# Experts in interleaved pairs: both experts' first products ahead of their third ones

### Which function is being tuned?

```python
D_MODEL = 1024; SEQ = 256; DEPTH = 2
N_EXPERTS = 16; TOP_K = 2; D_EXPERT = 512

def expert_block(args):
    xb, e = args
    h = jax.nn.silu(xb @ w1[e]) * (xb @ w3[e])
    return h @ w2[e]
...
    contrib = out_buf[dest] * gate_sorted.astype(u.dtype)[:, None]
    out = jnp.zeros((n_tok, d), u.dtype).at[tok_sorted].add(contrib)
```

### What was edited?

Two experts of a pair are worked through together. TensorE's order becomes: w1 and w3 of the first, w1 of the second, the transposes of the first's hidden rows, w3 of the second, w2 of the first, the transposes of the second, the sum into the output, the picks' transposes (once per pair now), w2 of the second. Blocks beyond an expert's first run in a loop of their own, ahead of the pair for its first expert and behind it for its second. The first expert's tokens have a buffer of their own (xe_second is the second buffer), filled within the pair before. The residual rows move into the first pair. Matrices are loaded in the order in which they were before, but the places are released in the new order of reading, so three arrangements of the places follow each other. The next layer's first two loads wait for w1 and w3 of the last expert.

```diff
-FIRST_PLACES = ((FIRST_KEPT, 0, 1), (2, 3, 4), (5, SEVENTH_KEPT, 0), (1, 2, 3))
-PLACES = ((4, 5, 0), (1, 2, 3))
+FIRST_PLACES = ((FIRST_KEPT, 2, 3), (0, 1, 4), (5, SEVENTH_KEPT, 2), (0, 1, 3))
+PLACES = (((4, 5, 0), (1, 2, 3)), ((4, 5, 1), (2, 0, 3)), ((4, 5, 2), (0, 1, 3)))
+FIRST_STREAM = ((2, 0, 1), (3, 0, 2), (0, 1, 0), (1, 1, 1), (4, 1, 2), (5, 2, 0))
+STREAM = ((0, 0), (0, 1), (0, 2), (1, 0), (1, 1), (1, 2))
+RELEASES = ((0, 0), (0, 1), (1, 0), (1, 1), (0, 2), (1, 2))
+def places_of(pair):
+    return FIRST_PLACES[2 * pair:2 * pair + 2] if pair < 2 else PLACES[(pair - 2) % len(PLACES)]
...
+        xe_second = sb("xe_second", [P, KD, BLOCK])
...
-                        if u == 0:
+                        if u == 2:
                             sp.wait_ge(y_ready, sp.snap(before_last))
                         else:
-                            sp.wait_ge((h1_ready, h3_ready, y_ready)[u - 1], sp.snap(done))
+                            sp.wait_ge({0: h1_ready, 1: h3_ready, 3: y_ready}[u], sp.snap(done))
...
-                for n, s in zip(range(1, RING + 1), range(RING)):
+                for s, e, i in FIRST_STREAM:
                     mixer_left(s, None)
-                    matrix(n // 3, n % 3, s)
+                    matrix(e, i, s)
                 filled(sp, l, ("gather", 1, KD // 2 - 1))
                 sp.dma_start(kept_seventh, w3_v[l, 2]).then_inc(kept_seventh_in, 16)
                 sp.wait_ge(blocks_ready, l + 1)
                 alone(sp)
-                expert_done(0)
...
+                pair_done(0)
+                once_read(0, 1)
+                matrix(2, 2, 2)
+                once_read(1, 0)
+                matrix(3, 0, 0)
+                once_read(1, 1)
+                matrix(3, 1, 1)
+                once_read(0, 2)
                 matrix(3, 2, 3)
-                once_read(2)
+                once_read(1, 2)
                 matrix(4, 0, 4)
-                expert_done(2)
-                once_read(0)
+                pair_done(1)
+                once_read(0, 0)
                 matrix(4, 1, 5)
...
+                for read, (q, i) in zip(RELEASES[2:], STREAM[2:]):
+                    once_read(*read)
+                    matrix(4 + q, i, places_of(2)[q][i])
+                for pair in range(3, MOE_PAIRS):
+                    pair_done(pair - 1)
+                    for read, (q, i) in zip(RELEASES, STREAM):
+                        once_read(*read)
+                        assert places_of(pair)[q][i] == places_of(pair - 1)[read[0]][read[1]]
+                        matrix(2 * pair + q, i, places_of(pair)[q][i])
+                pair_done(MOE_PAIRS - 1)
+                sp.reg_mov(before_last, sp.snap(first_done))
...
-                def expert(pair, q):
...
+                def silu_of(b):
+                    act.wait_ge(hid_ready, b)
+                    act.wait_ge(h1_ready, b + 1)
+                    nc.scalar.activation(silu_e, ps_h1[:, 0:T], ACT.Silu).then_inc(silu_ready, 1)
+                def turned_of(b):
+                    act.wait_ge(turn_ready, b + 1)
+                    nc.scalar.activation(turned[:, 0:2 * P], ps_turn[:, 0:2 * P], ACT.Copy).then_inc(turned_ready, 1)
+                def rows_of(b, q, split_count):
+                    act.wait_ge(y_split, split_count)
+                    act.wait_ge(y_ready, b + 1)
+                    for h in range(2):
+                        nc.scalar.activation(y_two[q * BLOCK:(q + 1) * BLOCK, h * HALF:(h + 1) * HALF],
+                                             ps_y[h * BLOCK:(h + 1) * BLOCK, :], ACT.Copy).then_inc(y_copied, 1)
+                def turned_late(b, after, split_count):
+                    act.wait_ge(y_ready, b + 1)
+                    turned_of(after)
+                    rows_of(b, 0, split_count)
+                    rows_of(after, 1, split_count)
+                def further(pair, q):
+                    n = act.value_load(blocks_i[0:1, bass.ds(2 * pair + q, 1)], min_val=1, max_val=T // BLOCK)
+                    alone(act)
+                    with act.If(n > 1):
+                        with act.Fori(1, n):
+                            b = act.snap(n_blk)
+                            split_count = act.snap(3 * act.snap(n_unit) - 2)
+                            silu_of(b)
+                            turned_of(b)
+                            rows_of(b, q, split_count)
+                            act.reg_add(n_blk, n_blk, 1)
+                            act.reg_add(n_unit, n_unit, 1)
+                def two_experts(pair):
+                    further(pair, 0)
+                    b = act.snap(n_blk)
+                    after = act.snap(b + 1)
+                    split_count = act.snap(3 * act.snap(n_unit) - 2)
+                    silu_of(b)
+                    silu_of(after)
+                    turned_of(b)
+                    turned_late(b, after, split_count)
+                    act.reg_add(n_blk, n_blk, 2)
+                    act.reg_add(n_unit, n_unit, 1)
+                    further(pair, 1)
                 with act.Fori(0, MOE_PAIRS) as pair:
-                    for q in range(2):
-                        expert(pair, q)
+                    two_experts(pair)
...
-                def split_y(b, gated_count, hi_count):
-                    dve.wait_ge(gates_summed, b)
+                def split_y(b, u, gated_count, hi_count):
+                    dve.wait_ge(gates_summed, u)
                     dve.wait_ge(y_copied, 2 * b)
                     v.scalar_tensor_tensor(out=y_gated, in0=y_two, scalar=slot_gate[:, 0:1], in1=gate_row[:, 1, :],
                                            op0=ALU.mult, op1=ALU.mult).then_inc(y_split, 1)
@@ -1386,62 +1440,115 @@
                     dve.wait_ge(y_split, hi_count)
                     v.tensor_tensor(y_parts[1][:], y_gated, y_parts[0][:], ALU.subtract).then_inc(y_split, 1)
-                def expert(pair, q, loaded=None):
+                def first_tokens(first):
+                    at_s = nc.s_assert_within(first + 0, 0, SLOTS)
+                    v.tensor_copy(xes[0], sorted_ch[:, :, bass.ds(at_s, BLOCK)]).then_inc(xe_first_ready, 1)
+                def tokens_of(b, first, i=0):
+                    dve.wait_ge(h3_ready, b)
+                    at_s = nc.s_assert_within(first + i * BLOCK, 0, SLOTS)
+                    v.tensor_copy(xes[1], sorted_ch[:, :, bass.ds(at_s, BLOCK)]).then_inc(xe_ready, 1)
+                def rows_picked(pos, e, q):
+                    for t in range(TT):
+                        pos_c = small(pos)[:, t, bass.ds(e, 1)]
+                        g_c = small(G)[:, t, bass.ds(e, 1)]
+                        ins = v.tensor_scalar(pick[:, t, q * BLOCK:(q + 1) * BLOCK], iota[:, 0:BLOCK],
+                                              pos_c, g_c, ALU.is_equal, ALU.mult)
+                    return ins
+                def hidden_of(b):
+                    dve.wait_ge(turn_ready, b)
+                    dve.wait_ge(silu_ready, b + 1)
+                    dve.wait_ge(h3_ready, b + 1)
+                    v.tensor_tensor(hid, ps_h3[:, 0:T], silu_e, ALU.mult).then_inc(hid_ready, 1)
+                def gates_of(u):
+                    dve.wait_ge(pick_turned, u)
+                    v.tensor_reduce(slot_gate[:], ps_h1[:, T:2 * T], AX_X, ALU.add).then_inc(gates_summed, 1)
+                    v.tensor_scalar(picked[:], ps_h1[:, T:2 * T], 0.0, None, ALU.is_gt).then_inc(picked_ready, 1)
+                def blocks_of(e):
+                    return dve.value_load(blocks_i[0:1, bass.ds(e, 1)], min_val=1, max_val=T // BLOCK)
+                def start_of(e):
+                    return dve.value_load(start_i[0:1, bass.ds(e, 1)], min_val=0, max_val=SLOTS)
+                def further(pair, q, n, first):
                     e = 2 * pair + q
-                    if loaded:
...
+                    alone(dve)
+                    with dve.If(n > 1):
+                        with dve.Fori(1, n) as i:
+                            b, u = dve.snap(n_blk), dve.snap(n_unit)
+                            gated_count, hi_count = dve.snap(3 * u - 2), dve.snap(3 * u - 1)
+                            tokens_of(b, first, i)
+                            dve.wait_ge(pos_step, dve.snap(dve.snap(n_further) + (l + 1)))
+                            col = small(POS_LEFT)[:, :, bass.ds(e, 1)]
+                            v.tensor_scalar(col, col, -float(BLOCK), None, ALU.add).then_inc(pos_step, 1)
+                            v.memset(pick[:, :, (1 - q) * BLOCK:(2 - q) * BLOCK], 0.0)
+                            dve.wait_ge(pos_step, dve.snap(dve.snap(n_further) + (l + 2)))
+                            rows_picked(POS_LEFT, e, q).then_inc(pick_ready, 1)
+                            split_y(b, u, gated_count, hi_count)
+                            hidden_of(b)
+                            gates_of(u)
+                            dve.reg_add(n_blk, n_blk, 1)
+                            dve.reg_add(n_unit, n_unit, 1)
```

(220 more changed lines are left out.)

45 lines of the change are left out of this document (removed).

### Where does the old version spend its time?

How to read it: one execution, slowest core, us unless ns; L and a number is a source line. 1 busy time by engine, 2 the same in 40 slices (tenths; PEclk the granted TensorE clock), 3 DMA queues, 4 the chain that set the end, 5 groups by cost and what they waited for, 6 DMA issues and landing times.

```text
span 1274.4 us, 22674 instructions
## 1 busy us (share of the span) xinstructions
PE 1197.9 (94%) x8908; PEld 939.3 (74%) x8909; DVE 685.6 (54%) x1339; ACT 452.7 (36%) x611; POOL 570.7 (45%) x263
## 2 busy tenths in 40 slices
PE   4999999999999999999989999999999899999995
PEld 1999998999987555555558989999999665555552
DVE  2385888554137534443443769893448555343435
ACT  1644334446515111221253442534664131121211
POOL 0998967679930000000037979778899100000000
PEclk9999999999999999999989999999999899999998
DMA  9876675656759999999658557644564699989994
GB/s 372 321 270 247 245 283 200 246 217 260 262 194 425 426 423 427 428 428 429 241 203 351 195 212 286 240 154 176 192 241 170 237 423 418 426 330 427 428 428 177
DMA packets 30588, 384.22 MB, mean 301 GB/s; under 512 B 4592, under 2 KB 4976, under 8 KB 7088
## 3 DMA queue, kind: packets, MB, share of 16 engines
q1 hardware_dynamic: 28528, 371.88, 72.3%
q0 software_dynamic: 1984, 11.27, 2.3%
HBM read 382.09 MB, written 1.05 MB: 301 GB/s over the span
## 4 chain that ended last, share of the span: by engine, by line
PE 83%; DMA 7%; DVE 6%; ACT 2%; issue 1%; POOL 1%; SPq 0%; DVEq 0%; ACTq 0%
PE bank L1546 41%; PE bank L1758 17%; PE bank L1782 9%; PE bank L1543 7%; DMA ring<-in_w 4%; DMA ring<-in_w_in 3%; PE bank L1724 2%; PE bank L1519 2%; DVE bank L964 2%; PE bank L1710 1%; ACT shared L856 1%; PE bank L1770 1%; PE bank L1507 1%; PE bank L1664 1%; PE bank L1795 1%
## 5 line engine op out<-in xcount | busy, mean ns | idle before, releaser
L574 POOL TENSOR_TENSOR w_lo<-ring,w_hi 128x1024 fp32r<-128x1024 f32 x224 | 554.0, 2508 | 402.0 <-DVE shift_ln L1464 270.8
L721 ACT ACTIVATE w_hi<-ring 128x1024 fp32r<-128x1024 f32 x224 | 227.9, 1054 | 343.8 <-PE bank L1546 138.3
L1546 PE MATMUL bank<-u_hi,w_hi 128*128 128x256 f32 x1152 | 331.5, 288 | 8.3 <-DVE ya_lo L1105 3.0
L1546 PE MATMUL bank<-u_hi,w_lo 128*128 128x256 f32 x1152 | 327.8, 285 | 0.0
L1546 PE MATMUL bank<-u_lo,w_hi 128*128 128x256 f32 x1152 | 327.8, 285 | 0.0
L1758 PE MATMUL bank<-ring,shared 128*64 128x256 f32 x2112 | 234.8, 380 | 3.7 <-DMA ring<-in_w 3.7
L1546 PEld LDWEIGHTS bank<-u_hi,w_hi 128*128 128x128 f32 x1152 | 222.7, 193 | 18.1 <-issue 12.1
L1546 PEld LDWEIGHTS bank<-u_lo,w_hi 128*128 128x128 f32 x1152 | 222.8, 193 | 0.8 <-issue 0.8
L1546 PEld LDWEIGHTS bank<-u_hi,w_lo 128*128 128x128 f32 x1152 | 222.6, 193 | 0.0
L1758 PEld LDWEIGHTS bank<-ring,shared 128*64 128x64 f32 x2112 | 154.1, 137 | 92.6 <-issue 15.7
L964 DVE SCALAR_TENSOR_TENSOR bank<-shared,chan_sb,bank 128x256 f32<-128x256 f32 x464 | 183.7, 481 | 0.4
(11 more groups left out here) (235 smaller groups left out, 1485.3 us busy)
## 6 DMA issues: line engine op xcount, KB each, us to landing
ring<-in_w SPq DMA_DIRECT2D x92, 2048.0 KB, 14.6
ring<-in_w_in SPq DMA_DIRECT2D x27, 2048.0 KB, 9.5
ring<-in_w_ada SPq DMA_DIRECT2D x24, 2048.0 KB, 8.2
ring<-in_w_gate SPq DMA_DIRECT2D x12, 2048.0 KB, 8.5
ring<-in_w_branch SPq DMA_DIRECT2D x12, 2048.0 KB, 8.3
shared<-in_w SPq DMA_DIRECT2D x4, 2048.0 KB, 9.8
ring<-in_w_o SPq DMA_DIRECT2D x4, 2048.0 KB, 10.3
shared<-in_rows POOLq DMA_DIRECT2D x3, 1024.0 KB, 5.0
```

Source lines behind the costliest of these rows:

```text
L574: nc.gpsimd.tensor_tensor(w_lo[:, u % RAW, chunk(c), :], w_raw(u)[:, chunk(c), :], w_hi[:, m % 2, chunk(c), :], ALU.subtract).then_inc(w_l ...
L721: nc.scalar.activation(w_hi[:, m % 2, chunk(c), :], w_raw(u)[:, chunk(c), :], ACT.Copy).then_inc(w_hi_ready, 1)
L1546: ins = mm(banks[i][:, j * T:(j + 1) * T], w[:, k, at_m * P:(at_m + 1) * P], a[:, k, :], **flags)
```

### What were the times without the change?

| | before |
|---|---|
| median of 3 runs | 1276.41 us |
| profiled execution's own time | 1276.34 us |
| its span | 1274.4 us |
| TensorE busy | 1197.9 us (94%) |
| VectorE / ScalarE busy | 685.6 us (54%) / 452.7 us (36%) |
| HBM read | 382.09 MB, 301 GB/s over the span |
| chain that ended last | PE 83%, DMA 7%, DVE 6% |

### What did the forecast say?

Transfers, 29.4 us per six matrices against TensorE's 23.7 us of work, were taken to bound the expert stages; net gains of about 2 us in layer 0 and 1 us in layer 1 gave 1273 us, between 1266 and 1281.

### What happened to the run time?

The kernel now needs 2.5% more time.

The changed kernel took 1308.57 us (median of 4 runs, 1302.36 to 1317.14) against 1276.3 us; the ratio is 1.0251, 95% interval 1.018 to 1.0321. The prediction was 1273 us, within 1266 to 1281.

What follows compares the result with a forecast made beforehand.

Steps and rivals of the forecast that it cites:

- The hidden waits: Expert stage, each pair of one-block experts (25.45 us): nearly 1.8 us are TensorE's waits for VectorE and ScalarE, which the change hides.
- TensorE will wait for late matrices instead: Both expert stages: TensorE reaches late matrices sooner and waits there, so until then 14 us saved per layer are worth nothing.
- The tail behind the last w3: Layer 1's end: grows by a third product, 3.65 us, and the output sum, 2.05, less about 1.4 of waits: +4.3 us.
- The hole in the transfers: Layer 1, near 1130 us: 5.5 us while a two-block expert holds its places; reached 5 us earlier, it fills, gaining about 5.5 us.
- The way to the other side: Both expert stages: the hole stays and both layers pay the 4.3 us tail, giving 1285 us; slower by over 0.5%: 0.12.

### Why was the prediction wrong?

**What it left out, and the main cause.** The prediction's step was that each pair loses about 1.8 us of waits, so that TensorE comes to the late matrices sooner. It failed: the pairs did lose those waits, but most of them gained a longer one, which the prediction had put at nothing. The changed kernel came out 32 us slower for the most part because TensorE waited for its own instructions. Its loop over the experts was written out for three pairs, and after each pair it jumps over two loops for further blocks, which this data enters for only 3 of its 32 experts. TensorE stood idle 44.7 us in 18 gaps that nothing in the profile released, up to 10.99 us each, and worked on at a lower clock after the long ones. With every expert cut to one block, the changed kernel took 1278.0 us and the kernel before 1246.8 us; with those never-run loops taken out of TensorE's program alone, 1258.0 us, and the idle time fell from 50.7 to 0.3 us. So 20 of those 31 us are the code's; the 11 us left come with the new order of products and its later waits for matrices (see below). The kernel before, uncut and in its own order, went from 1278.0 to 1352.4 us when its loop was written out for three pairs with two never-run bodies behind each. The changed kernel with its loop shortened to one pair (and the matrices loaded in another order for it) had 12.6 us of such idle time and took 1288.7 us. The packets of instructions in an expert stage show the same: 5 before and 26 in the changed kernel, 7 with the never-run loops taken out, and 9 with the loop of one pair, none of them behind that loop's first turns (1144 to 1274 us). The prediction costed products, waits and transfers, but never the program itself: it read the diff's places and order and passed over what its loops do to the jumps. The table of DMA queues had a row for it, 55 packets of instructions, and the chain of the kernel before showed none of them on the way, which holds only for its short loop.

The Trainium skill's page "Runtime: NRT & Kernel Launch" (section "Instruction fetch mechanics") says that instructions come in 16 KiB blocks of 256 and that "Branching breaks sequential prefetch." The trace agrees in the size, 1.61 MB in 98 packets is 16.4 KB each, and in the stalls behind jumps. The same section of the Trainium skill gives TensorE room for 2048 instructions. By an estimate from that page of the Trainium skill and from the counts of the trace, which has 348 matmuls and weight loads for a pair and 184 for each skipped body, the loop of three pairs has 3 x 716 = 2148 with its bodies, too many, and 1044 without them; the loop of one pair has 716. The runs agree as far as they go, since the two shorter loops ran without gaps once loaded; where between 1044 and 2148 the limit lies was not run. That section of the Trainium skill also says that there are only two lines (512 instructions), and there the runs decide otherwise: loops of 716 and 1044 turned without being fetched again.

**The hidden waits: right.** The prediction held that about 1.8 us per pair of waits for VectorE and ScalarE would go. A pair took 25.45 us before and 23.78 us after where no gap stood in it (1150.13 to 1173.91 us), 1.67 us less, and those waits fell from 20.7 to 1.3 us in all.

**"TensorE will wait for late matrices instead": right in kind, but covered up.** In the changed kernel no wait for a matrix was left, since the gaps kept TensorE behind the transfers. With one block per expert and the never-run loops taken out the waits came, 34.6 us in 12, against 12.0 us in 12 in the kernel before cut to one block.

**The tail behind the last w3, +4.3 us: right where it could be seen.** In layer 0, with one block per expert and the never-run loops taken out, the way from the landing of w3 to the end of the last third product measured 13.2 us, against 8.9 us in the kernel before cut to one block: 4.3 us. The prediction charged it to layer 1 alone, because layer 0 ends in further blocks; with one block each that reason is gone, and both stages grew, by 4.9 and 5.0 us. In the changed kernel itself no late w3 was left, so there the tail is not shown.

**The hole in the transfers: wrong.** It was to be filled because TensorE would come some 5 us earlier. It stayed, as the slices of the changed kernel's layer 1 (1057 to 1288 us in 40 equal slices) show, with 45 GB/s in one where before had 48:

```profile
GB/s 416 338 417 428 424 437 417 389 426 414 434 420 440 417 437 352 45 386 424 431 420 437 420 431 420 426 420 253 431 426 434 423 431 428 423 421 426 397 20 3
```

The gaps ate TensorE's gain, which was to fill it: TensorE reached the expert of two blocks 79.2 us after the stage's start (1136.61 us) and 78.8 us before (1115.91 us). Whether it would fill without them was not run: without gaps there is only the kernel with one block per expert.

**The way to the other side.** The prediction's strongest one, the hole staying and two longer tails, gave 1285 us. The hole did stay, and the longer stages were shown with one block per expert, 9.9 us in the two layers. The changed kernel took 1308.6 us, and the cost of its code, 20 us in the kernel cut to one block, was in no term of the prediction.

### What carries over to other kernels?

When a change writes out a loop or puts seldom-run bodies into it, count the instructions of the loop, skipped ones too, before the matmuls: here a loop of one pair ran free from its second turn on and one of three pairs with skipped bodies cost 20 us or more, while the same three pairs without them had 0.3 us of such idle time. Idle time put down to "issue" on the bounding engine, at the same program point each time, with more packets on the instruction queue, is the mark of it. And hiding waits in a stage whose transfers are the slower side bought nothing, while the longer chain behind the last transfer was paid in full: with one block per expert and the never-run loops taken out, the stages took 4.9 and 5.0 us more than in the kernel before cut in the same way.

### What did the runs show of the hardware beyond that?

- An idle gap lowers the granted clock: 96 matmuls took 10.36 us at 1.00, 12.27 us at a mean of 0.86 after a gap of 3.29 us, and 13.09 us at 0.80 after one of 10.99 us. A wait of 4.4 us for a matrix did the same in the kernel cut to one block with the never-run loops taken out: 32 matmuls took 5.36 us in place of 3.7, at a mean of 0.72 (521 to 527 us). Many waits of up to 1.2 us, as in the kernel before cut to one block (12 of them), left the clock at 1.00 in the two stretches read (583 to 588 and 1193 to 1197 us). So in these traces a long wait cost more than its own length, and the short ones read did not.
- A short jump and a long one differ: over one never-run body of 40 matmul calls nothing was lost, over two bodies of 52 calls, with the loop of one pair, up to 4.2 us where the code was met for the first time.
- The cost of a gap varies, with the transfers at 422 to 429 GB/s in the three that were read: at the same jump back 10.99 and 6.33 us in one run. The changed kernel's times spread over 14.8 us, those of the kernel before over 6.8 us. Whether a gap is shorter with the transfers idle was not tried.
